# Delta-net layers: the forward direction's scan moved between the merges, the backward direction's four pairs run in two halves, outputs normalised by token

## The edit

The forward scan (all four pairs, in two groups) no longer runs beside the backward one. Its keys, inverse and update products are put between the stages of the forward and backward merges; the states and values of all its steps are kept, and its output products run later, one chunk per backward step. The backward scan runs all four pairs in four steps, pairs 0 and 1 half a step ahead of pairs 2 and 3. The outputs now stand with tokens on partitions, one bank for a chunk: the operands of the output products are swapped, and the norm is taken per token (square on ScalarE, sum on VectorE, root, product), turned back by transposes, and gated and split, chunk by chunk, from the last chunk to the first. The 64-block turns move 64 rows and not 128. The slab loads and splits of w_o_dn wait for other events, and the gates' product waits for all four chunks. GpSimd's key factors move ahead of the second unit matrices. The core of the diff:

```diff
 # TensorE, after the forward merge of pairs 0 and 1
-            for d in range(2):
-                ...
-                    for u, b, q in both:
-                        for k in range(8):
-                            last = nc.tensor.transpose(tl(pair2(b + 1), k), tl(mat(q, d), k), C("ident"))
+            def merge(d, p):
+                ...
+                    for k in range(8):
+                        last = nc.tensor.transpose(tiles(BANK[b + 1], 8)[:, k, :], tl(mat(q, d), k)[h0:h0 + 64, :], C("ident")[h0:h0 + 64, h0:h0 + 64])
+            def first_keys(step, g):
+                pe.wait_ge(*first_scan("s", step - 1, g))
+                for i, p in enumerate((2 * g, 2 * g + 1)):
+                    last = mm(tl(BANK[4 + g], i), tl(A(10 + p), step), tl(HISTORY[step], p), start=True, stop=True)
+                last.then_inc(dn["ks"], 1)
+            ...
+            steps = merge(0, 2)
+            next(steps)
+            next(steps)
+            first_inverse(0, 0)
+            fill_pe(BANK[7], 4)
+            next(steps)
+            next(steps)
+            first_update(0, 0)
+            next(steps)
+            queries(0)
+            first_inverse(0, 1)
+            first_keys(1, 0)
+            fill_pe(BANK[0], 8)
+            pe.wait_ge(*nth("inv", INVERSE_ROWS[1]))
+            steps = merge(1, 0)
+            next(steps)
+            next(steps)
+            next(steps)
+            first_update(0, 1)
+            queries(1)
+            next(steps)
+            first_inverse(1, 0)
+            first_keys(1, 1)
+            next(steps)
+            first_update(1, 0)
+            first_inverse(1, 1)
+            steps = merge(1, 2)
+            next(steps)
+            first_update(1, 1)
+            first_keys(2, 0)
+            next(steps)
+            queries(2)
+            first_keys(2, 1)
+            first_inverse(2, 0)
+            next(steps)
+            first_update(2, 0)
+            first_inverse(2, 1)
+            next(steps)
+            queries(3)
+            first_update(2, 1)
+            first_keys(3, 0)
+            next(steps)
+            first_keys(3, 1)
+            first_inverse(3, 0)
+            first_inverse(3, 1)
             pe.wait_ge(*nth("t64", 8))
-            for g in range(2):
-                chains = [(c, 2 * g + c // 2, c % 2) for c in range(4)]
-                for step in range(NCH):
-                    ...
+            def first_out(n):
+                ...
+                            mm(tl(out, p), tl(qdec(p, 0), n), tl(HISTORY[n], p), start=False, stop=False, skip_group_check=True)
+                        for hh in range(2):
+                            c0 = p * P + hh * 64
+                            last = mm(out[:, c0:c0 + 64], tl(qkd(p, 0), hh * NCH + n), VALUES[n][:, c0:c0 + 64], start=False, stop=False,
+                                      skip_group_check=True)
+            for step in range(NCH):
+                if step:
+                    second_keys(step, 0)
+                    second_keys(step, 1)
+                    second_update(step - 1, 2)
+                    second_update(step - 1, 3)
+                    second_out(step - 1, 0)
+                    second_out(step - 1, 1)
+                second_inverse(step, 0)
+                second_inverse(step, 1)
+                first_out(NCH - 1 - step)
+                if step:
+                    second_keys(step, 2)
+                    second_keys(step, 3)
+                second_update(step, 0)
+                second_update(step, 1)
+                if step:
+                    second_out(step - 1, 2)
+                    second_out(step - 1, 3)
+                second_inverse(step, 2)
+                second_inverse(step, 3)
+            turn_out(0)
+            ...
+            turn_out(1)
+            fill_pe(BANK[4], 6)
+            turn_out(2)
+            fill_pe(BANK[4], 6)
+            turn_out(3)
+            fill_pe(BANK[4], 4)
-            fills = {("square", 0): 3, "sums": 4, "turned": 3, "gains": 4}
-            norms_pe(pe, y_norm(l), seed=QUERY_ROWS, between=lambda place: fill_pe(BANK[7], fills.get(place, 0)))
 # ScalarE: zeroing of the states moves here from GpSimd; values of the forward scan between the copies of the merges
+            nc.scalar.activation(ARENA[:, SEQ:4 * SEQ].rearrange("p (k c) -> p k c", c=P), nothing.broadcast_to([P, 12, P]), ACT.Copy)
+            nc.scalar.activation(STATE_1.rearrange("p (k c) -> p k c", c=P), nothing.broadcast_to([P, PAIRS, P]), ACT.Copy).then_inc(dn["zero"], 1)
 # VectorE, after the backward blocks: diagonal copies of both merges, and rest and state of the forward scan between the query products
+            blocks_back(0)
+            query_keys(0, 0)
+            query_keys(0, 1)
+            first_rest(1, 0)
+            blocks_back(2)
+            first_rest(1, 1)
+            ...
 # w_o_dn: its slabs are loaded and split
-                split_weights(pool, KB, 4, first=lambda s: pool.wait_ge(*nth("o", 1 if s < 2 else 2)))
+                split_weights(pool, KB, 4, first=lambda s: pool.wait_ge(*(nth("o", NCH) if 0 < s < 3 else nth("oc", NCH))))
+                        sp.wait_ge(*dn_at("oc", n, 4))
-            gemm_pe(pe, 8, (lambda k: branch_hi(4 + k), lambda k: branch_lo(4 + k)), kb=4, ready=h_split, late=True)
+            chunks = need(h_split, NCH)
+            gemm_pe(pe, 8, (lambda k: branch_hi(4 + k), lambda k: branch_lo(4 + k)), kb=4, ready=lambda k: (h_split, chunks), late=True)
```

More of the change, by code:

```diff
@@ L1479, in build, with by_row, of_chunk, first_scan @@
         QUERY_ROWS = FACTORS[0:64, :]
-        def y_norm(l):
-            return norm_blocks(6, PAIRS, "half", 64 * EPS, 1.0 / DN_D, src=lambda p: BANK[p][:], ready=lambda p: nth("oz", p + 1),
-                               sqs=[DX[:, 0:SEQ], DX[:, SEQ:]], root=VTOK[0:64, :])
+        def by_row(x):
+            return x.rearrange("p (r c) -> p r c", c=64)
+        def of_chunk(first, n):
+            return ARENA[:, first * SEQ:(first + PAIRS) * SEQ].rearrange("p (k c) -> p k c", k=PAIRS)[:, :, n * P:(n + 1) * P]
+        def first_scan(name, step, g):
+            return nth(name, 2 * (step - (name in ("ks", "r"))) + g + 1)
+        def second_scan(name, step, p):
+            return nth(name, (8 if name in ("vn", "vz") else 6) + 4 * (step - (name in ("ks", "r"))) + p + 1)
+        def query_pick(p):
+            at = CST["pick2"][0] + 62 - 2 * p
+            return CONST[:, at:at + 64]
         def first_blocks(d):
@@ L1570, in delta_act, with merge_copies @@
             keep(6)
-            for d in range(2):
+            act.wait_ge(*nth("row_psum", 2))
+            nc.scalar.activation(SEEDS.rearrange("p (n r) -> p n r", n=NCH), tiles(BANK[5][:, 0:256], NCH)[:, :, 0:8], ACT.Copy
+                                 ).then_inc(dn["oz"], 1)
+            def merge_copies(d, p):
                 blocks, (h0, h1) = first_blocks(d), first_half(d)
-                for p in range(0, PAIRS, 2):
-                    both = [(4 * d + q, 3 * (q % 2), q) for q in (p, p + 1)]
-                    for u, b, q in both:
[L1576 to L1605, removed]
@@ L1620, in delta_act @@
-            norms_act(act, y_norm(l))
+                both = [(4 * d + q, 2 * (q % 2), q) for q in (p, p + 1)]
+                for u, b, q in both:
+                    act.wait_ge(*nth("x32_psum", u + 1))
+                    for c0, c1 in blocks:
+                        last = nc.scalar.activation(X32[q % 2][32 * c1:32 * c1 + 32, :], BANK[b][32 * c1:32 * c1 + 32, 0:256], ACT.Copy)
+                    last.then_inc(dn["x32"], 1)
+                yield
+                if d == 0:
+                    act.wait_ge(*nth("inv", INVERSE_COLS[0]))
+                    for c in range(4):
+                        last = nc.scalar.activation(*diagonal(0, p, c), ACT.Copy)
+                    last.then_inc(dn["diag"], 1)
@@ new lines, in merge_copies @@
+                for u, b, q in both:
+                    act.wait_ge(*nth("t32_psum", u + 1))
+                    for c0, c1 in blocks:
+                        last = nc.scalar.activation(tiles(mat(q, d), 8)[32 * c0:32 * c0 + 32, :, 32 * c1:32 * c1 + 32],
+                                                    tiles(BANK[b][:, 256:512], 8)[32 * c0:32 * c0 + 32], ACT.Copy)
+                    last.then_inc(dn["t32"], 1)
+                yield
+                for u, b, q in both:
+                    act.wait_ge(*nth("turn_psum", u + 1))
+                    if u < 2:
+                        act.wait_ge(*nth("inv", TURNED_IN))
+                    nc.scalar.activation(tiles(L64[q % 2], 8)[h0:h0 + 64], tiles(BANK[b + 1], 8)[h0:h0 + 64], ACT.Copy).then_inc(dn["turn"], 1)
@@ new lines, in merge_copies @@
+                yield
+                for u, b, q in both:
+                    act.wait_ge(*nth("x64_psum", u + 1))
+                    nc.scalar.activation(L64[q % 2][h1:h1 + 64, :], BANK[b][h1:h1 + 64, :], ACT.Copy).then_inc(dn["x64"], 1)
```

(275 more changed lines are left out.)

301 lines of the change are left out of this document (137 added, 164 removed).

## The computation

```python
def step(state, inp):                      # over chunks, per head
    qd, kd, ui, wi, qki, gt = inp
    v_new = ui - jnp.einsum("bhcd,bhde->bhce", wi, state)
    o = jnp.einsum("bhcd,bhde->bhce", qd, state) + jnp.einsum("bhcj,bhje->bhce", qki, v_new)
    state = state * gt[..., None, None] + jnp.einsum("bhcd,bhce->bhde", kd, v_new)
    return state, o

def bidir_gated_deltanet(q, k, v, beta, g):
    fwd = gated_delta_chunked(q, k, v, beta[:, :, 0], g[:, :, 0])
    flip = lambda t: jnp.flip(t, axis=1)
    bwd = flip(gated_delta_chunked(flip(q), flip(k), flip(v), flip(beta[:, :, 1]), flip(g[:, :, 1])))
    return fwd + bwd
...
    # o is then normalised per head, times its gain, times silu(z), and goes through w_o_dn
    y_dn = o.reshape(b, s, DN_V).astype(x.dtype) @ w_o_dn[l]
    gates = jax.nn.sigmoid(gate_logit).reshape(b, s, N_BRANCH, D_MODEL)
    mixed = gates[:, :, 0] * y_attn + gates[:, :, 1] * y_dn
```

## Where the time went without the edit

| what | value |
|---|---|
| time, median of 3 runs | 3423.02 us (3422.93 to 3426.19) |
| span of the profiled execution | 3419.3 us |
| granted TensorE clock, mean of the span | 0.996 |
| TensorE busy | 3370.2 us, 99% of the span |
| VectorE, ScalarE, GpSimd busy | 1851.2, 1446.2, 1950.5 us |
| TensorE's share of the chain that ended last | 90% |
| scan in layer 0, layer 1 | from 410 to 453 us, from 1278 to 1321 us |

### Profiler output for the unedited kernel

How to read it: one execution, slowest core, us unless ns; L and a number is a source line. 1 busy time by engine, 2 the same in 40 slices (tenths; PEclk the granted TensorE clock), 3 DMA queues, 4 the chain that set the end, 5 groups by cost and what they waited for, 6 DMA issues and landing times.

```text
span 3419.3 us, 53900 instructions
## 1 busy us (share of the span) xinstructions
PE 3370.2 (99%) x21149; PEld 2850.1 (83%) x21149; DVE 1851.2 (54%) x3170; ACT 1446.2 (42%) x2618; POOL 1950.5 (57%) x1236
## 2 busy tenths in 40 slices
PE   8999999999999999999999999999999999999999
PEld 6777778999877768898987787789897888779898
DVE  6465747747546574783832364357374124357463
ACT  4335535545233563562611243346162135236251
POOL 6433356868544333686865444447676565536675
PEclk9999999999999999999999999999999999999999
DMA  3221123322223102333232211122333223213232
GB/s 137 83 84 35 39 81 106 104 99 98 88 81 116 45 16 85 105 105 104 97 103 86 92 62 62 62 81 93 105 99 114 81 93 104 80 58 111 94 106 93
DMA packets 85017, 298.02 MB, mean 87 GB/s; under 512 B 9464, under 2 KB 11640, under 8 KB 84400
## 3 DMA queue, kind: packets, MB, share of 16 engines
q1 hardware_dynamic: 83296, 291.16, 25.5%
q0 software_dynamic: 1296, 3.15, 0.3%
q10 hardware_dynamic: 192, 0.47, 0.1%
HBM read 285.88 MB, written 8.86 MB: 86 GB/s over the span
## 4 chain that ended last, share of the span: by engine, by line
PE 90%; DVE 6%; ACT 2%; issue 1%; DMA 0%; POOL 0%; SPq 0%; DVEq 0%; ACTq 0%; POOLq 0%
PE PSUM L421 15%; PE PSUM L420 15%; PE PSUM L419 15%; PE PSUM L2175 7%; PE PSUM L2177 7%; PE PSUM L2176 7%; PE PSUM L1153 2%; PE PSUM L1154 2%; PE PSUM L1155 2%; DVE SLABS L1834 1%; DVE OUTER_PRODUCT L1831 1%; PE PSUM L1193 1%; PE PSUM L1177 1%; PE PSUM L1165 1%; PE PSUM L2766 1%
## 5 line engine op out<-in xcount | busy, mean ns | idle before, releaser
L323 POOL TENSOR_SCALAR W_HIS<-SLABS 128x1024 fp32r<-128x1024 f32 (+3 forms) x286 | 318.0, 1112 | 743.6 <-DMA SLABS<-w_k 721.6
L325 POOL TENSOR_TENSOR W_LOS<-SLABS,W_HIS 128x1024 fp32r<-128x1024 f32 (+3 forms) x286 | 720.4, 2519 | 23.9
L420 PE MATMUL PSUM<-H_LO,W_HIS 128*128 128x512 f32 x1168 | 461.3, 395 | 0.0
L2176 PE MATMUL PSUM<-H_LO,W_HIS 128*128 128x256 f32 x1600 | 449.0, 281 | 0.0
L421 PE MATMUL PSUM<-ACT_HI,W_LOS 128*128 128x512 f32 x928 | 368.6, 397 | 0.0
L419 PE MATMUL PSUM<-ACT_HI,W_HIS 128*128 128x512 f32 x928 | 367.2, 396 | 0.5 <-DVE ACT_LO L570 0.5
L419 PE MATMUL PSUM<-H_HI,W_HIS 128*128 128x512 f32 x912 | 367.0, 402 | 0.6 <-issue 0.6
L421 PE MATMUL PSUM<-H_HI,W_LOS 128*128 128x512 f32 x912 | 361.9, 397 | 0.0
L420 PE MATMUL PSUM<-ACT_LO,W_HIS 128*128 128x512 f32 x896 | 353.9, 395 | 0.0
L615 DVE TENSOR_TENSOR PSUM<-PSUM,FACTORS 128x512 f32<-128x512 f32 x150 | 103.9, 696 | 393.3 <-PE PSUM L421 358.4
L2176 PEld LDWEIGHTS PSUM<-H_LO,W_HIS 128*128 128x128 f32 x1600 | 301.8, 189 | 0.4
(11 more groups left out here) (620 smaller groups left out, 8451.0 us busy)
## 6 DMA issues: line engine op xcount, KB each, us to landing
SLABS<-w_k SPq DMA_DIRECT2D x406, 512.0 KB, 3.3
SLABS<-w_k SPq DMA_DIRECT2D x32, 768.0 KB, 4.3
SLABS<-w_k SPq DMA_DIRECT2D x32, 640.0 KB, 4.0
X<-w_k SPq DMA_DIRECT2D x2, 2048.0 KB, 8.7
SLABS<-w_k SPq DMA_DIRECT2D x16, 256.0 KB, 2.9
ARENA<-gate_rows SPq DMA_DIRECT2D x8, 512.0 KB, 5.9
X<-xT SPq DMA_DIRECT2D x4, 512.0 KB, 6.6
gate_rows<-RT SPq DMA_DIRECT2D x8, 256.0 KB, 2.0
```

The lines of the kernel that those rows point to most:

```text
L323: nc.gpsimd.tensor_scalar(hi, raw, 1.0, 0.0, MUL, ADD).then_inc(pool_step, 1)
L325: nc.gpsimd.tensor_tensor(lo, raw, hi.bitcast(F), SUB).then_inc(slab_split[s], 1)
L420: mm(out, w_hi, rhs[1](k), start=False, stop=False)
L2176: mm(out, tl(hi, k), rhs[1](k), start=False, stop=False, skip_group_check=True)
```

## Measured

The kernel now needs 1.2% more time.

The changed kernel takes 3469.74 us (median of 4 runs, 3451.27 to 3470.87) against 3423.63 us before (median of 4 runs, where the table of before has 3): ratio 1.012, 95% interval 1.0097 to 1.0143. It is slower by 46 us where 12 us less had been forecast. One of the four runs after took 3451.27 us, at a mean clock of 0.984; the other three took 3469.38 to 3470.87 us at 0.978 or 0.979.

The account below looks back on a forecast made before the run. Bound by TensorE with short hops to other engines; +2 + 5 - 8.5 - 5.5 = -7 us per layer, -6 after queueing, -12 over two layers: 3411 us, 8 times in 10 from 3396 to 3426.

Parts of the forecast that it names:

- every product was priced at full clock: Scan step of four chains: 1.09 + 0.89 + 1.73 + 1.10 + 1.02 = 5.83 us without waits; moved products, about 13 us, priced likewise.
- The strongest way to the other side: Merge stages wait for scaled values and states, merges grow 13 us not 5, clock falls in gaps: 3430 us; slower: 0.17.
- The rest of the sum: Per layer +2 + 5 - 8.5 - 5.5 = -7 us; less 1 us for queueing, -6; -12 us over two layers.
- the forward stage: Forward merges get extra ScalarE work and may pass the end of the inversion by 2 us.
- the backward merges: 10 us of moved products go between them; three engines near 25 us wait for each other; stage grows by 5 us.
- the scan: Backward scan with the forward outputs: about 8.5 us a step, with short stalls 36 us for 44.5.
- the tail of the norm: Norm by chunk overlaps the scan; a tail of some 8 us remains of the 13.5.
- 3 us of the moved products: About 3 us of the forward scan's moved TensorE products fall under the backward inversion, where VectorE is the limit.

## Afterwards

### Why the prediction was wrong

The main cause of the slowdown is TensorE's clock. With the scan's small products interleaved, and the turns of the matrix merges (their transposes through TensorE) cut from 128 to 64 rows, TensorE ran a large part of the merges at 1.2 GHz and not at 2.4. Putting the turns back to 128 rows, and nothing else, brought the kernel from 3469.74 to 3428.89 us, 41 of the 46 us that it had lost, although that edit adds work to TensorE.

- **The step that failed: every product was priced at full clock.** The prediction took the durations of products from the scan of the kernel before, where the granted clock was 1.00, and used them for the merges, where the clock of before was already 0.87 and 0.94. Those two numbers were the warning: TensorE fell to its lower level in these stages already, and came back when the full turns had run. The change cut those turns to half their rows and columns. After it the forward and backward merges of layer 0 stood at a mean clock of 0.65 and 0.71 and took 44.2 and 41.6 us, for 30.7 and 26.3 before. The forecast was +2 and +5 us for them; they gave +13.5 and +15.3.
- **The size of it by the mean clock.** If each microsecond at half clock lost half of itself, the profiled execution would have lost (1 - 0.979) x 3467.3 = 73 us after and (1 - 0.996) x 3419.3 = 14 us before. The difference, 59 us, is more than the 48 us by which the span grew. This is an upper estimate, as part of that time was not TensorE's to lose, and without the fall the new order gains some us, as the run with full turns and the zeroing on GpSimd shows (below).
- **The strongest way to the other side was named for the wrong mechanism.** It had the merges slowed by waits, with the clock falling in the gaps, and gave 3430 us. But TensorE was recorded busy for 40.64 of the 41.60 us of the backward merges. Filling products that compute nothing, put into the merges, made the kernel 27 us faster (3443.17 us): a schedule that only waited would have become slower or stayed.
- **The hole from the zeroing was not the main cause.** ScalarE zeroes the states ahead of a copy that TensorE waits for, 2.19 us of idle time just before the clock falls. But in the kernel before, which has no such wait, the clock falls at the same place, and with the zeroing moved to GpSimd the merges of layer 0 still stood at 0.71 and 0.68; that kernel's 3454.95 us has an interval that overlaps that of the changed kernel. The hole has a smaller price: with full turns already back, moving the zeroing took the time from 3428.89 to 3419.83 us.
- **The rest of the sum was nearly right, but for the forward stage.** With turns over 128 rows and the zeroing on GpSimd the kernel took 3419.83 us, 0.14% less than before (interval 0.05% to 0.24%). There the backward merges grew by 5.4 us (forecast 5), the scan took 36.6 us (forecast 36), the tail of the norm 8.3 us (forecast 8). The term that was off even there is the forward stage, +6.5 us and not +2. The prediction took VectorE's inversion for the limit of that stage and laid 3 us of the moved products under it. But TensorE was busy for 36.49 of its 37.2 us, and ended 4.8 us behind the inversion, 8 filler products (2.10 us) included. So in layer 0 a gain of 0.9 us was left, from 352 us to the product with w_o_dn. Over the whole kernel it was 4 us by the medians, where 12 us had been forecast; the two profiled executions are equally long (3419.4 and 3419.3 us), so the traces do not show where these 4 us lie.
- **The narrow turns alone are not enough.** In the old order, the same cut of the turns gave 3429.15 us (ratio 0.9999 to 1.0028), with executions from 3421 to 3445 us at mean clocks that differ alike. The loss of 46 us needs the new order as well. Why the old order mostly recovers and the new one does not was not shown, nor what it is in a full turn that brings the clock back: issuing every narrow turn twice made the turns of the second forward merge as long as full ones (3.67 us for 3.65), but the clock stayed down behind them, and the kernel took 3453.18 us.

The Trainium skill, page "TensorE: Matmul & The Clock Gate", section "What's actually happening", describes a gate that by default holds the array at 1.2 GHz and is released by recent activity. The trace agrees as to the two levels. The section's picture of an idle engine does not carry over: here the clock was low for about 24 (2 x 0.29 x 41.6) of the 41.6 us of the backward merges, in which the records show TensorE busy for all but one.

### What to carry to other kernels

Read the granted clock of a stage before you price its products, and treat a stage at 0.87 or 0.94 as one that may fall: there, an instruction that is cut to half its rows and columns can cost far more than it saves. Here the cut saved 0.7 us a merge at full clock, eight times in the kernel, and putting it back in the new order gained 41 us. When a stage gets slower while TensorE stays busy, put a few full-size products of no use into it; if the time falls, as by 27 us here, it is not waiting that made the stage slower, and the clock is the first thing to look at.

### What was not expected of the hardware

TensorE can stay at 1.2 GHz for a long stretch while its records show it at work: a mean clock of 0.65 over 44.2 us means that it spent about 31 us of them (2 x 0.35 x 44.2) at the lower level, with 41.55 us recorded busy. Four products of 128x512 in the middle of that stretch (2.05 us) and the narrow turns behind them did not raise it; with full turns (3.30 us) behind the same four products it was back. Eight such products in a row at the end of the stretch brought it back too. And one program can fall in some executions and not in others: the old order with narrow turns ran in 3422.95 us at a mean clock of 0.996 and in 3439.08 us at 0.988.
